# Interleaving the next head's q/k/v projections with the current head's chunk loop in a hybrid decoder trunk

### Which function is being tuned?

```python
h = rmsnorm(x, g_norm1)
z = h @ w_in
q, k, v, g, a_lr, glu_a, glu_b, gate_a, gate_b = jnp.split(z, split_idx, axis=-1)
log_a = jax.nn.log_sigmoid((a_lr @ w_a2 + b_a)) / GLA_GATE_TAU
q = q.reshape(B, T, GLA_HEADS, GLA_DK) * (GLA_DK ** -0.5)      # 4 heads, DK 256, DV 512
...
# gated linear attention, chunk by chunk:
#   S_t = diag(a_t) S_(t-1) + k_t^T v_t ,  o_t = q_t S_t
o, s_gla_new = gla_chunked(q, k, v, log_a, s_gla)
o = rmsnorm(o, g_gla_norm)
o = o.reshape(B, T, GLA_DV_TOTAL) * jax.nn.silu(g)
y_a = o @ w_o_gla
...
u = glu_a * jax.nn.sigmoid(glu_b)
c = layernorm(depthwise_conv31(u) + b_dw)
y_b = jax.nn.silu(c) @ w_pw2
mixed = jax.nn.sigmoid(gate_a) * y_a + jax.nn.sigmoid(gate_b) * y_b
x = x + mixed @ w_out
hf = rmsnorm(x, g_norm2)
x = x + jnp.square(jax.nn.relu(hf @ w_ff1)) @ w_ff2
```

### Which lines change?

The q/k and v projections of head h+1 become units of one token block each and are issued by one more generator in the chunk steps of head h: two units in each step, three in the first. The last v block and all nine g blocks of head h+1 stay behind the chunk loop of head h. Head 0's projections stay ahead of its loop, and head 3's loop gets no units. The buffers `qk`, `vv`, `gs` are not doubled: block tb of q/k is overwritten in step tb, and block tb-1 of v in step tb, after their last reads. So that this can be ordered, each of the three buffers gets one dependency record per block. The load of a weight slot is issued with the first unit that uses it.

```diff
--- before.py
+++ after.py
@@ -611,7 +611,9 @@
         qk = R3.alloc((9, 512), BF16)
         vv = R3.alloc((9, 512), BF16)
         gs = R3.alloc((9, 512), BF16)
-        r_qk, r_vv, r_gs = Res(), Res(), Res()
+        r_qkb = [Res() for _ in range(9)]
+        r_vvb = [Res() for _ in range(9)]
+        r_gsb = [Res() for _ in range(9)]
         G = {k: Ring([R4.alloc((256,), F32) for _ in range(1)]) for k in ("e1", "nla", "erb", "eb", "enb")}
         G["dec"] = Ring([R3.alloc((32,), F32) for _ in range(2)])
         qdr = Ring([R4.alloc((256,), BF16) for _ in range(2)])
@@ -635,36 +637,49 @@
         ATS = R3.alloc((128,), BF16); r_ATS = Res()
         vS = R5.alloc((512,), BF16); r_vS = Res()
         decS = R5.alloc((32,), F32); r_decS = Res()
+        pm_slots = {}
+
+        def proj_unit(hh, kind, tb):
+            if (hh, kind) not in pm_slots:
+                if kind == "qk":
+                    pm_slots[(hh, kind)] = load_w([(w_in_v[:, :, C_Q + hh * 256:C_Q + (hh + 1) * 256], 0, 256),
+                                                   (w_in_v[:, :, C_K + hh * 256:C_K + (hh + 1) * 256], 256, 256)])
+                elif kind == "v":
+                    pm_slots[(hh, kind)] = load_w([(w_in_v[:, :, C_V + hh * 512:C_V + (hh + 1) * 512], 0, 512)])
+                else:
+                    pm_slots[(hh, kind)] = load_w([(w_in_v[:, :, C_G + hh * 512:C_G + (hh + 1) * 512], 0, 512)])
+            slot, r_sl = pm_slots[(hh, kind)]
+            T = 128 if tb < 8 else 64
+            bk, r_bk = banks.next()
+            mm_group(bk[0:T, :], [(hT[:, kc, tb * 128:tb * 128 + T], slot[:, kc, :]) for kc in range(16)],
+                     [r_hT, r_sl], [r_bk])
+            if kind == "qk":
+                evac_copy("act" if tb % 2 else "dve", qk[0:T, tb, :], bk[0:T, :], [r_bk], [r_qkb[tb]])
+            elif kind == "v":
+                evac_copy("dve" if tb % 2 else "act", vv[0:T, tb, :], bk[0:T, :], [r_bk], [r_vvb[tb]])
+            else:
+                P.op("act", lambda e: e.activation(out=gs[0:T, tb, :], in_=bk[0:T, :], func=AF.Silu),
+                     reads=[r_bk], writes=[r_gsb[tb]])
+                P.op("pool", lambda e: e.tensor_tensor(out=gs[0:T, tb, :], in0=gs[0:T, tb, :],
+                                                       in1=ggn_b[0:T, :], op=ALU.mult),
+                     reads=[r_gsb[tb], r_cst], writes=[r_gsb[tb]])
+
+        def proj_gen(units):
+            for (hh, kind, tb) in units:
+                proj_unit(hh, kind, tb)
+                yield
+
         mask = cst[:, K_MASK:K_MASK + 128]
         maskS = cst[:, K_MASKS:K_MASKS + 64]
 
         for h in range(4):
-            slot, r_sl = load_w([(w_in_v[:, :, C_Q + h * 256:C_Q + (h + 1) * 256], 0, 256),
-                                 (w_in_v[:, :, C_K + h * 256:C_K + (h + 1) * 256], 256, 256)])
-            for tb in range(9):
-                T = 128 if tb < 8 else 64
-                bk, r_bk = banks.next()
-                mm_group(bk[0:T, :], [(hT[:, kc, tb * 128:tb * 128 + T], slot[:, kc, :]) for kc in range(16)],
-                         [r_hT, r_sl], [r_bk])
-                evac_copy("act" if tb % 2 else "dve", qk[0:T, tb, :], bk[0:T, :], [r_bk], [r_qk])
-            slot, r_sl = load_w([(w_in_v[:, :, C_V + h * 512:C_V + (h + 1) * 512], 0, 512)])
-            for tb in range(9):
-                T = 128 if tb < 8 else 64
-                bk, r_bk = banks.next()
-                mm_group(bk[0:T, :], [(hT[:, kc, tb * 128:tb * 128 + T], slot[:, kc, :]) for kc in range(16)],
-                         [r_hT, r_sl], [r_bk])
-                evac_copy("dve" if tb % 2 else "act", vv[0:T, tb, :], bk[0:T, :], [r_bk], [r_vv])
-            slot, r_sl = load_w([(w_in_v[:, :, C_G + h * 512:C_G + (h + 1) * 512], 0, 512)])
-            for tb in range(9):
-                T = 128 if tb < 8 else 64
-                bk, r_bk = banks.next()
-                mm_group(bk[0:T, :], [(hT[:, kc, tb * 128:tb * 128 + T], slot[:, kc, :]) for kc in range(16)],
-                         [r_hT, r_sl], [r_bk])
-                P.op("act", lambda e, T=T, tb=tb, bk=bk: e.activation(out=gs[0:T, tb, :], in_=bk[0:T, :], func=AF.Silu),
-                     reads=[r_bk], writes=[r_gs])
-                P.op("pool", lambda e, T=T, tb=tb: e.tensor_tensor(out=gs[0:T, tb, :], in0=gs[0:T, tb, :],
-                                                                   in1=ggn_b[0:T, :], op=ALU.mult),
-                     reads=[r_gs, r_cst], writes=[r_gs])
+            if h == 0:
+                for tb in range(9):
+                    proj_unit(0, "qk", tb)
+                for tb in range(9):
+                    proj_unit(0, "v", tb)
+                for tb in range(9):
+                    proj_unit(0, "g", tb)
             S = S_all[:, h]
             sbf0, r_sbf0 = Sbf.next()
             evac_copy("act", sbf0, S, [r_S[h]], [r_sbf0])
@@ -683,13 +698,13 @@
                 kt, r_kt = (ktS, r_ktS) if sample else ktr.next()
                 P.op("dve", lambda e: e.scalar_tensor_tensor(
                     out=qd[0:T, :], in0=qk[0:T, tb, 0:256], scalar=0.0625, in1=eb[0:T, :], op0=ALU.mult, op1=ALU.mult),
-                    reads=[r_qk, r_eb], writes=[r_qd])
+                    reads=[r_qkb[tb], r_eb], writes=[r_qd])
                 P.op("dve", lambda e: e.tensor_tensor(
                     out=ki[0:T, :], in0=qk[0:T, tb, 256:512], in1=enb[0:T, :], op=ALU.mult),
-                    reads=[r_qk, r_enb], writes=[r_ki])
+                    reads=[r_qkb[tb], r_enb], writes=[r_ki])
                 P.op("dve", lambda e: e.tensor_tensor(
                     out=kt[0:T, :], in0=qk[0:T, tb, 256:512], in1=erb[0:T, :], op=ALU.mult),
-                    reads=[r_qk, r_erb], writes=[r_kt])
+                    reads=[r_qkb[tb], r_erb], writes=[r_kt])
                 yield
                 tbk, r_tbk = tbanks.next()
 
@@ -736,7 +751,7 @@
                 on, r_on = onr.next()
                 P.op("dve", lambda e: e.scalar_tensor_tensor(
                     out=on[0:T, :], in0=bkO[0:T, :], scalar=ss[0:T, 2:3], in1=gs[0:T, tb, :], op0=ALU.mult, op1=ALU.mult),
-                    reads=[r_bkO, r_ss, r_gs], writes=[r_on])
+                    reads=[r_bkO, r_ss, r_gsb[tb]], writes=[r_on])
                 banks.release(r_bkO)
                 yield
                 transpose_to_T(on, r_on, T, oT, r_oT, tb * 128, nchunks=4, kc0=h * 4)
@@ -753,8 +768,8 @@
                 banks.hold(r_bkO)
                 mm_group(bkO[0:T, :], [(AT[0:T, 0:T], vv[0:T, tb, :])] +
                          [(qkT[:, dc, 0:T], sbf[:, dc, :]) for dc in range(2)],
-                         [r_AT, r_vv, r_qkT, r_sbf], [r_bkO])
-                yield from state_update_g(kt, r_kt, 128, vv[:, tb, :], r_vv, S, r_S[h], dec, r_dec, lambda dc: dc * 2)
+                         [r_AT, r_vvb[tb], r_qkT, r_sbf], [r_bkO])
+                yield from state_update_g(kt, r_kt, 128, vv[:, tb, :], r_vvb[tb], S, r_S[h], dec, r_dec, lambda dc: dc * 2)
                 if tb < 7:
                     nsbf = Sbf.next()
                     evac_copy("act", nsbf[0], S, [r_S[h]], [nsbf[1]])
@@ -800,7 +815,7 @@
 
             cS = {}
             run_gens([stageA(8, cS)])
-            evac_copy("act", vS[0:64, :], vv[0:64, 8, :], [r_vv], [r_vS])
+            evac_copy("act", vS[0:64, :], vv[0:64, 8, :], [r_vvb[8]], [r_vS])
             P.op("pe", lambda e: e.matmul(bkOS[0:64, :], lhsT=ATS[0:64, 0:64], rhs=vS[0:64, :], start=True, stop=False),
                  reads=[r_ATS, r_vS], writes=[r_bkOS])
             ctx = {}
@@ -815,11 +830,22 @@
                 gens.append(stageB(tb, ctx, cur, res))
                 gens.append(sample_seq_g(2 * tb, cS))
                 gens.append(sample_seq_g(2 * tb + 1, cS))
+                if h + 1 < 4:
+                    units = [(h + 1, "qk", tb)]
+                    if tb == 0:
+                        units += [(h + 1, "qk", 8), (h + 1, "v", 8)]
+                    else:
+                        units += [(h + 1, "v", tb - 1)]
+                    gens.append(proj_gen(units))
                 run_gens(gens)
                 if "sbf" in res:
                     cur = res["sbf"]
                 ctx = nxt
             run_gens([norm_gate_g(8, 64, bkOS, r_bkOS)])
+            if h + 1 < 4:
+                proj_unit(h + 1, "v", 7)
+                for tb in range(9):
+                    proj_unit(h + 1, "g", tb)
         if DEBUG:
             P.op("sp", lambda e: e.dma_start(out=dbg["oT"], in_=oT), reads=[r_oT], dma="out")
             P.op("sp", lambda e: e.dma_start(out=dbg["hT"], in_=hT), reads=[r_hT], dma="out")
```

### What did one profiled run look like?

How to read it: one execution, slowest core, us unless ns; L and a number is a source line. 1 busy time by engine, 2 the same in 40 slices (tenths; PEclk the granted TensorE clock), 3 DMA queues, 4 the chain that set the end, 5 groups by cost and what they waited for, 6 DMA issues and landing times.

```text
span 3877.9 us, 49340 instructions; the slowest of 8 cores (3842.3 to 3877.9 us)
## 1 busy us (share of the span) xinstructions
PE 3207.8 (83%) x17477; PEld 1550.5 (40%) x17477; DVE 1221.2 (31%) x1902; ACT 738.4 (19%) x1496; POOL 201.0 (5%) x197
## 2 busy tenths in 40 slices
PE   1677678596687775799998779998889999999996
PEld 0344333243243332344444334443344444444442
DVE  2222322403214124122220231112235544555447
ACT  2111323313224133111111432110130011000112
POOL 0000001101011011000000000000000000000000
PEclk9988687595685775899999999999979999999998
DMA  5322421532613616523231225447414444443343
GB/s 121 54 33 33 109 71 44 140 62 87 136 22 130 114 44 146 93 30 52 30 49 31 44 44 81 72 66 158 76 22 68 69 70 78 66 66 66 66 66 125
DMA packets 217527, 284.51 MB, mean 73 GB/s; under 512 B 6673, under 2 KB 170049, under 8 KB 212306
## 3 DMA queue, kind: packets, MB, share of 16 engines
q0 software_dynamic: 167376, 163.65, 28.4%
q1 hardware_dynamic: 49919, 117.70, 9.1%
HBM read 399.64 MB, written 48.74 MB: 116 GB/s over the span
## 4 chain that ended last, share of the span: by engine, by line
PE 75%; DMA 10%; ACT 7%; issue 4%; DVE 3%; DVEq 0%; ACTq 0%; SPq 0%; POOL 0%; POOLq 0%
PE bank L295 71%; DMA AW<-w_in 4%; ACT R L286 2%; PE bankOS L785 1%; DMA R<-x_smp 1%; ACT R L373 1%; DMA R<-x_main 1%; DMA R<-x_pre 1%; ACT R L984 1%; DMA R<-sc_in 1%; PE tbank L417 1%; DVE R L980 0%; DVE R L385 0%; DMA R<-w_dw 0%; ACT R L727 0%
## 5 line engine op out<-in xcount | busy, mean ns | idle before, releaser
L295 PE MATMUL bank<-AW,R 128*128 128x512 bf16 (+2 forms) x5632 | 1201.5, 376 | 119.4 <-DMA AW<-w_in 87.1
L295 PE MATMUL bank<-R,AW 128*128 128x512 bf16 (+1 forms) x7168 | 1185.9, 328 | 12.5 <-DVE R L971 7.2
L295 PEld LDWEIGHTS bank<-AW,R 128*128 128x128 bf16 (+1 forms) x5632 | 558.9, 100 | 752.9 <-issue 178.4
L295 PEld LDWEIGHTS bank<-R,AW 128*128 128x128 bf16 x7168 | 565.1, 98 | 624.3 <-issue 32.9
L295 PE MATMUL bank<-R 128*128 128x512 bf16 (+2 forms) x1912 | 413.8, 369 | 46.8 <-DVE R L288 32.1
L1106 DVE TENSOR_TENSOR R<-bank,R 128x512 f32<-128x512 f32 (+1 forms) x576 | 397.1, 690 | 120.2 <-PE bank L295 74.3
L295 PEld LDWEIGHTS bank<-R 128*128 128x128 bf16 (+1 forms) x1912 | 155.3, 102 | 285.7 <-issue 165.7
L1091 ACT ACTIVATE R<-bank 128x512 f32<-128x512 f32 (+1 forms) x192 | 84.1, 471 | 850.1 <-PE bank L295 849.8
L288 DVE CAST R<-bank 128x256 bf16<-128x256 f32 (+3 forms) x100 | 51.7, 517 | 583.4 <-PE bank L295 378.4
L1092 DVE SCALAR_TENSOR_TENSOR R<-bank,R 128x512 bf16<-128x512 f32 (+1 forms) x192 | 102.9, 536 | 379.5 <-ACT R L1091 372.9
L417 PE MATMUL tbank<-AC,R 128*128 128x128 bf16 (+1 forms) x560 | 79.1, 298 | 132.5 <-ACT R L286 39.8
(11 more groups left out here) (119 smaller groups left out, 1512.4 us busy)
## 6 DMA issues: line engine op xcount, KB each, us to landing
AW<-w_ff POOLq DMA_DIRECT2D x32, 2048.0 KB, 15.2
AW<-w_in POOLq DMA_DIRECT2D x20, 2048.0 KB, 15.7
R<-sg_in SPq DMA_DIRECT2D x64, 512.0 KB, 4.3
sg_s<-R SPq DMA_DIRECT2D x64, 512.0 KB, 3.0
AW<-w_in POOLq DMA_DIRECT2D x28, 1024.0 KB, 11.5
R<-x_main SPq DMA_DIRECT2D x16, 1024.0 KB, 9.5
R<-x_pre SPq DMA_DIRECT2D x8, 1024.0 KB, 5.6
AW<-w_o_gla POOLq DMA_DIRECT2D x4, 2048.0 KB, 14.3
```

The costliest lines, as they stand in the source:

```text
L295: ins = e.matmul(out, lhsT=l, rhs=r, start=(i == 0), stop=(i == n - 1))
```

### How fast was the old version?

| | |
|---|---|
| time before, median of 2 runs | 4147.58 us (4146.69 to 4148.47) |
| the profiled execution's own time | 3879.5 us |
| its span, slowest of 8 cores | 3877.9 us (cores 3842.3 to 3877.9) |
| mean granted TensorE clock of the two dies | 0.882, 0.882 |
| busy share: PE, DVE, ACT, POOL | 83%, 31%, 19%, 5% |
| chain that ended last, by engine | PE 75%, DMA 10%, ACT 7%, issue 4%, DVE 3% |
| on that chain, waits for `AW<-w_in` | 4% |

### Faster or slower?

The kernel now needs 2.5% less time.

The changed kernel is faster: the ratio of its time to that of the kernel before is 0.9754, 95% interval 0.9728 to 0.978. The fastest executions of the two are 3773.56 and 3868.73 us. The 4147.58 us of the page before came from executions 7% longer than undisturbed ones, and kernels are compared here by undisturbed executions and cores alone, so the forecast of 4005 us stands against 0.9754 x 4147.58 = 4046 us. In the profiled executions the span went from 3877.9 to 3777.3 us.

The account below looks back on a forecast made before the run. TensorE bounds the projections, a dependent TensorE-ScalarE-VectorE chain the chunk loop. Per head 61 - 10 - 4 - 5 = 42 us, three heads 126, taken as 140 us: 4005 us, range 3925 to 4070; chance 0.87 of over 2% faster.

Parts of the forecast that it names:

- The units in the wait: Chunk loop, each step: the v unit falls into TensorE's wait of 3.7 us for ScalarE.
- The clock: Mixed chunk loop: nearly full clock expected, against 0.55 before, since the similarly interleaved prefix stage shows 0.89.
- The strongest way to slower: Mixed loop stays at 1.2 GHz: step 27 us, each head loses some 40 us, 4265 us; chance of slower 0.02.
- The length of a step: Chunk loop: 16.5 us a step with two units, against 15.2 before; 10 us more over eight steps.
- VectorE's work queued behind the new evacuations: Chunk step: part of VectorE's 7.5 us of work queues behind the new evacuations, so TensorE will not be gapless.
- The waits for weights: TensorE's waits for q/k, v and g weights stay: 20 us a head against 15 before.
- 61 us moved: 17 of 27 units, 61 us a head, move from the dense projections into the chunk loop, for three of four heads.
- the extra unit: The third unit in a head's chunk loop, beyond two a step, costs 4 us.
- the forecast of 140 us: Whole gain: 42 us a head, three heads 126 us, raised to 140 us for the longer timed executions.
- The 14 us added for the timed executions being longer than the profiled one: Whole kernel: the gain of 126 us over three heads was raised to 140 us because timed executions are longer.

### Why was the prediction right?

**What moved the time.** The kernel got 2.5% faster because the v projections of the next head run in a wait that the chunk loop had in each step: before its `bankOS` matmuls (those on the states of the sample sequences) TensorE waited 3.6 to 3.8 us for ScalarE. Over three heads that wait fell from 102 to 6 us. With the v units alone in the loop the three heads took 126 us less than before, with the q/k units alone 28 us less, and with both, as in the change, 100 us less. Of the 126 us 34 are shorter waits for weights, whose loads that kernel issues at other places. A unit is the 16 matmuls of one token block. A step with a v unit takes 15.0 us, one without any 15.4; a step with a q/k unit alone 19.05 us, the unit's whole 3.6 us more.

**The units in the wait.** It was said that the v unit of 3.57 us falls into the wait of 3.7 us: right to 0.3 us, and it is the core of the result.

**The clock.** From the prefix stage (the earlier stage of the kernel), which is interleaved in the same way and shows a clock of 0.89, nearly full clock was expected in the mixed loop. It came out between: the granted clock over the five steps measured is 0.83, and within a step TensorE swings between its two levels:

```profile
688.39:780.22 91.83, 78.99 (x326) 34.40 (x327) 36.41 (x64) 33.61 (x74) 9.16 (x10) 0.83 0.36 115
...
705.52:725.54 20.02, 17.40 (x66) 7.33 (x67) 9.35 (x18) 6.33 (x15) 1.83 (x2) 0.74 0.35 106
688.39:705.52 17.13, 14.71 (x66) 6.57 (x67) 5.90 (x10) 6.98 (x16) 1.83 (x2) 0.90 0.38 124
```

```profile
650.40:742.70 92.30, 64.64 (x198) 28.95 (x199) 42.72 (x75) 37.61 (x82) 11.00 (x12) 0.56 0.41 137
```

(busy time by stretch; the changed kernel: five steps, a long one, a short one; then the kernel before: six steps). The v unit, ahead of which TensorE has worked 8 to 10 us without a wait, takes 3.61 us, the pace of 2.4 GHz; the q/k unit, ahead of which stand small matmuls and waits of 0.9 to 2.4 us, takes 4.4 to 5.2 us, partly at 1.2 GHz. The Trainium skill (TensorE: Matmul & The Clock Gate, "A second HAM failure mode: psum-queue depth-cycling") describes such a swing between the two levels for a kernel that idles briefly and often between groups of matmuls; the trace agrees. The higher clock took 39 us from TensorE's busy time over three heads, of which 28 us came back as waits for VectorE. The strongest way to slower, a loop that stays at 1.2 GHz with steps of 27 us, did not happen; even with the q/k units alone the loop had 0.68.

**The length of a step: the term that was mis-sized.** 16.5 us was forecast, 10 us more over eight steps; it is 18.4 us against 15.4, 24 us more. The 16.5 us were made of some 6 us for the step's own matmuls at full clock, 7.1 us for the two units and 3.4 us of waits. Measured over the five steps: 7.4 us of own matmuls (10.8 us before), 8.4 us for the units and 2.6 us of waits. So the waits were rather over-priced, and what was missing is busy time, 2.7 us a step, since part of the work still ran at half clock.

VectorE's work queued behind the new evacuations was named, but as a cause of waits, and its price lies in the clock: every other step takes 20.0 instead of 17.1 us (TensorE busy 17.4 instead of 14.7 us), since the evacuation of the v unit stands in VectorE's queue ahead of products that could run during that unit, TensorE then waits 1.4 us for a bank and drops to half clock. With all evacuations on ScalarE the steps took 17.0 to 17.5 us and three heads 25 us less, 8 us a head. The other 16 us a head are what two units a step cost in the loop even so, where 10 were forecast.

**The waits for weights.** 5 us more per head were forecast, 2 us were measured (45.7 against 39.2 us over three heads). They are still a full term: with the weights loaded ahead of the loop the three heads took 32 us less.

**What was left out of the sum.** In the kernel before, the load of the next head's weights ran against the last sample states of the loop, and the last step waited 10.8, 8.4 and 7.5 us for ScalarE, which itself waited for these states (total us over three heads, times, longest us):

```profile
ACT R L286 <- DMA R<-sg_in: 24.4, 6, 8.9
```

In head 0's loop the states of the last step could be used 11 us after their load was issued, where such loads took 4.1 us in the steps before. In the changed kernel the weight load is issued elsewhere, its trace shows no wait of ScalarE for a state in the three heads, and the wait of TensorE is gone, some 5 us a head beyond the usual wait. That the two loads slow each other is read from this coincidence; no run moved this load alone.

**The sum.** Per head: 61 us moved, less 24 for the steps, 4 for the extra unit and 2 for weights, plus 5 for the last step: 36 us, where 33 were measured (100 over three heads) and 42 were forecast. The kernel gained 2.5% where the forecast of 140 us meant 3.4%. The 14 us added for the timed executions being longer than the profiled one had no row behind them. Two misses to the good side, 3 us for weights and 5 us for the last step, hid more than half of the 14 us a head by which the steps came out too long; this part of the closeness is luck. The forecast range meant 1.9 to 5.4% less, and the result lies in its slower part.

### What carries over to other kernels?

Before interleaving independent work, list the waits of the engine by place in the step: here a unit was free where it stood in a wait of its own length, and elsewhere cost what it cost outside. Put the evacuation of such a unit on the engine that has nothing waiting behind it (25 us over three heads here), and issue the loads of its weights at least one load ahead of its first use (32 us). A gap that closes on one engine opens the next one; here the waits for VectorE grew by 28 us as those for ScalarE fell by 96.

### What did the runs show of the hardware?

A short wait of TensorE can cost more through the clock than by itself: in long steps a wait of 1.4 us was followed by 10 us in which matmuls of 512 columns took twice their time (two in 1.06 us instead of 0.62 us); with the evacuation moved, 25 us went over three heads, 21 of them from the busy time. The wait alone does not decide it. Of the twelve such waits in the changed kernel (core 7) three were followed by matmuls at full pace, as here in head 2's loop:

```profile
1226.98 0.37 PE L295 MATMUL bank<-R 64*128 64x512 bf16 x1 [1.40 <-DVE R L752]
1227.29 0.62 PE L800 MATMUL bankOS<-R 128*64 128x512 bf16 x2
```

What else it takes stays open.

The place of a unit decides about the clock as well as about the wait: with one unit a step in both kernels, the loop had 0.68 with the unit away from the wait for ScalarE and 0.82 with it inside.
